# Opening stage of a hybrid scan and expert block: tokens turned plain, modulation products in column halves, gate products behind the quads

**Profiler page.** The page is one execution under the profiler, slowest core; times in us unless marked ns, Lnnn a source line. Parts: engine busy times, 40 slices in busy tenths (PEclk is TensorE's granted clock), DMA queues, the critical chain, the costliest instruction groups (busy, mean ns, idle before and its releaser), DMA issues.

```text
span 1160.7 us, 19226 instructions
## 1 busy us (share of the span) xinstructions
PE 1024.2 (88%) x7030; PEld 617.7 (53%) x7031; DVE 569.4 (49%) x1332; ACT 346.8 (30%) x489; POOL 244.3 (21%) x277
## 2 busy tenths in 40 slices
PE   6899999967999976999995699999999999599980
PEld 1444444423677674455554366666666675366650
DVE  5655877875999984544556122222222222122224
ACT  3715666546544431123222011111111111011113
POOL 3000002131113111001101323232333333223230
PEclk9999999988999988999997799999999999799995
DMA  9821257530231324622225676987646479979938
GB/s 362 304 78 64 91 186 205 145 81 5 65 84 44 71 73 141 245 108 81 84 91 181 227 244 213 332 277 239 213 117 210 106 213 303 342 231 341 309 88 298
DMA packets 104627, 205.84 MB, mean 177 GB/s; under 512 B 9912, under 2 KB 39240, under 8 KB 104208
## 3 DMA queue, kind: packets, MB, share of 16 engines
q1 hardware_dynamic: 87280, 175.66, 43.8%
q0 software_dynamic: 14736, 28.66, 11.1%
q10 hardware_dynamic: 2576, 1.07, 0.5%
HBM read 171.49 MB, written 27.05 MB: 171 GB/s over the span
## 4 chain that ended last, share of the span: by engine, by line
PE 69%; DMA 13%; DVE 12%; ACT 3%; issue 2%; SPq 1%; POOL 0%; POOLq 0%; DVEq 0%; ACTq 0%
DMA arena<-w 10%; PE bank L1627 10%; PE bank L1654 10%; PE bank L1636 9%; PE bank L1401 6%; PE bank L1570 6%; PE bank L1393 6%; PE bank L1373 3%; PE bank L1431 3%; PE bank L1461 3%; PE bank L1525 2%; PE bank L1338 2%; DMA arena<-w_mod 2%; PE bank L1446 1%; PE bank L1448 1%
## 5 line engine op out<-in xcount | busy, mean ns | idle before, releaser
L823 ACT ACT_TABLE_LOAD x40 | 51.3, 1283 | 423.4 <-PE bank L1627 423.4
L1627 PE MATMUL bank<-arena 128*64 128x256 f32 x1280 | 148.5, 386 | 20.8 <-DMA arena<-w 19.5
L1296 DVE TENSOR_TENSOR arena<-arena,bank 128x128 f32<-128x128 f32 x80 | 23.0, 288 | 261.4 <-ACT arena L823 208.6
L1636 PE MATMUL bank<-arena 128*64 128x128 f32 x2560 | 146.6, 273 | 0.0
L1654 PE MATMUL bank<-arena 128*64 128x512 f32 x640 | 146.2, 598 | 0.0
L1636 PEld LDWEIGHTS bank<-arena 128*64 128x64 f32 x2560 | 142.5, 137 | 5.7
L1627 PEld LDWEIGHTS bank<-arena 128*64 128x64 f32 x1280 | 93.3, 139 | 86.9 <-issue 45.9
L1570 PE MATMUL bank<-arena 128*128 128x512 f32 x256 | 113.3, 596 | 1.5 <-DVE arena L1151 1.5
L575 POOL DMA_INDIRECT arena<-normed_tokens,arena x42 | 42.9, 1022 | 292.5 <-DVE arena L1273 259.7
L1654 PEld LDWEIGHTS bank<-arena 128*64 128x64 f32 x640 | 42.4, 136 | 75.2 <-issue 75.2
L1461 PE MATMUL bank<-arena 128*128 128x512 f32 x128 | 63.4, 644 | 17.1 <-ACT arena L677 10.1
(11 more groups left out here) (293 smaller groups left out, 1429.8 us busy)
## 6 DMA issues: line engine op xcount, KB each, us to landing
arena<-w SPq DMA_DIRECT2D x48, 2048.0 KB, 16.8
arena<-w_mod SPq DMA_DIRECT2D x16, 1024.0 KB
arena<-w_mod SPq DMA_DIRECT2D x4, 2048.0 KB, 9.6
arena<-arena SPq DMA_DIRECT2D x16, 288.0 KB, 3.8
arena<-x SPq DMA_DIRECT2D x2, 2048.0 KB, 15.3
arena<-w_in SPq DMA_DIRECT2D x2, 2048.0 KB, 20.6
arena<-w_out SPq DMA_DIRECT2D x4, 1024.0 KB, 13.4
arena<-x SPq DMA_DIRECT2D x8, 512.0 KB, 4.1
```

The lines of the kernel that those rows point to most:

```text
L823: A(sl, banks[0][:, 0:2 * HC], ACT.Silu).then_inc(S4["sl_ready"], 1)
L1627: mm = nc.tensor.matmul(banks[0][TT * g:TT * g + TT, 0:2 * HC], x_block(k), ew1[s_][:, k, 2 * HC * g:2 * HC * g + 2 * HC], start=(k == 0), ...
L1636: mm = nc.tensor.matmul(banks[1 + c][TT * g:TT * g + TT, 0:HC], x_block(k), ew3[s_][:, k, f0:f0 + HC], start=(k == 0), stop=(k == KD - 1))
```

**Old kernel.**

| what | value |
|---|---|
| time, median of 3 | 1162.74 us (1161.52 to 1163.13) |
| profiled execution | 1162.25 us, span 1160.7 us |
| TensorE busy | 1024.2 us (88%) |
| VectorE busy | 569.4 us (49%) |
| ScalarE busy | 346.8 us (30%) |
| GpSimd busy | 244.3 us (21%) |
| chain that ended last | PE 69%, DMA 13%, DVE 12%, ACT 3% |

**Computes.**

```
# x (1, 1024, 1024), ctx (1, 256, 1024), float32
silu_c, silu_cc = silu(c), silu(c_ctx)
mod  = (silu_c  @ w_mod + b_mod)          # 6 x 1024: shift, scale, gate of both sub-layers
modc = (silu_cc @ w_mod + b_mod)
p_lat = (rmsnorm(x,   g1) * (1 + sc1)  + sh1)  @ w_in      # 1024 -> 1536 = u, r, q (512 each)
p_ctx = (rmsnorm(ctx, g1) * (1 + sc1c) + sh1c) @ w_in
s5_lat  = s5_mixer(u_ctx, u_lat, ...)     # two directions, 32 groups of 16 channels, 64 states
lru_lat = rglru_mixer(r_ctx, r_lat, ...) * gelu(q_lat)     # the gate product
x = x + ga1 * (concat(s5_lat, lru_lat) @ w_out)
x = x + ga2 * hier_moe(rmsnorm(x, g2) * (1 + sc2) + sh2)   # 16 experts, top 2 in the top group
out = rmsnorm(x, final_g)
```

**Modification.**

- The tokens are loaded ahead of w_mod. Each latent group is normalised and turned as before, but taken from PSUM by a plain copy; once shift and scale exist, they are applied in SBUF, in place.
- w_mod comes in eight parts of 256 columns in four buffers. Each part's two halves of 128 columns go to two column halves of TensorE (output partitions 0 and 1, and 64 and 65), with one small copy for each half.
- The first 128 columns of w_r are loaded by themselves. The first two r products run before the context tokens are normalised and turned; the product r(1,0) now comes before r(0,2).
- On VectorE the magnitudes move between the fourth and the fifth part's copies, the power ratio ahead of the context's normalisation, and the tables ahead of the VectorE share of the context's evacuations.
- The eight gate products leave the loop over the quads for a loop of their own behind it.
- Some semaphores are shared between stages; their waits are the same in number and place.

```diff
--- before
+++ after
...
@@ -93,11 +93,12 @@
         xT = at(0, KD, NTOK)
         w_u, w_r = at(40, KD, 512), at(56, KD, 512)
-        wmod = [at(74 + 16 * i, KD, 512) for i in range(2)]
+        MC = 8
+        wmod = [at(74 + 8 * i, KD, 256) for i in range(4)]
         xs = at(106, 8, D)
-        xc = at(138, 2, D)
+        xc, junkc = at(106, 2, D), at(114, D)
         junk = at(146, D)
-        mrow = at(195, 2 * D, parts=2)
+        mrow = [arena[ST * h:ST * h + 2, 195 * KB:195 * KB + D] for h in range(2)]
         ph, phc, mag = at(179, 64, 17), at(183.25, 64, 17), at(187.5, 64, 17)
         pt = [at(191.75 + 0.25 * i, 64) for i in range(12)]
...
-            _, grp, k = job
+        count, place, pe_at = {"act": 0, "dve": 0}, {}, {}
...
+        eng_of = lambda grp, k: ("dve", "act")[k % 2 if grp == 2 else int(k in (1, 3, 6))]
+        for grp in range(2):
+            for k in range(KD):
+                planned(("xT", grp, k), eng_of(grp, k))
+        planned(("modcol",), "dve")
+        for grp in range(2):
+            for k in range(KD):
+                planned(("scale", grp, k), eng_of(grp, k))
+        for k in range(KD):
+            planned(("xT", 2, k), eng_of(2, k))
+        for job in [("xT", g, k) for g in range(2) for k in range(KD)] + [("modcol",)] + [("xT", 2, k) for k in range(KD)]:
+            pe_at[job] = len(pe_at) + 1
...
+        def bank_xT(grp, k):
+            return banks[(0, 1, 6, 7)[k % 4] if grp == 2 else k % 4]
+
+        def take_xT(eng, e, grp):
+
             v = int(grp == 2)
             w = P * len(tiles_of(grp))
...
+            for k in range(KD):
+                if eng_of(grp, k) != e:
+                    continue
+                eng.wait_ge(pe_job, pe_at[("xT", grp, k)])
+                dst, src = xT[:, k, 512 * grp:512 * grp + w], bank_xT(grp, k)[:, 0:w]
+                if grp < 2 and e == "act":
+                    ins = nc.scalar.activation(dst, src, ACT.Copy)
+                elif grp < 2:
+                    ins = nc.vector.tensor_copy(dst, src)
+                elif e == "act":
+                    ins = nc.scalar.activation(dst, src, ACT.Identity, bias=shcol[:, k, v:v + 1], scale=sccol[:, k, v:v + 1])
+                else:
+                    ins = nc.vector.tensor_scalar(dst, src, sccol[:, k, v:v + 1], shcol[:, k, v:v + 1], ALU.mult, ALU.add)
+                ins.then_inc(evac[e], 1)
+
+        def scale_xT(eng, e, grp):
+
+            for k in range(KD):
+                if eng_of(grp, k) != e:
+                    continue
+                x_ = xT[:, k, 512 * grp:512 * grp + 512]
+                after_evac(eng, ("xT", grp, k))
+                if e == "act":
+                    ins = nc.scalar.activation(x_, x_, ACT.Identity, bias=shcol[:, k, 0:1], scale=sccol[:, k, 0:1])
+                else:
+                    ins = nc.vector.tensor_scalar(x_, x_, sccol[:, k, 0:1], shcol[:, k, 0:1], ALU.mult, ALU.add)
+                ins.then_inc(evac[e], 1)
...
         pairs_of = ((0,), (1, 2), (3,), (4, 5), (6,), (7,), (), ())
         r_jobs = [("r", m, n) for m in range(4) for n in range(3)]
         u_jobs = [("u", m, n) for m in range(4) for n in range(3)]
-        order = r_jobs[0:6] + [("G", 0)] + r_jobs[6:9] + [("G", 1)] + r_jobs[9:12] + [("G", 2)]
+        order = r_jobs[0:2] + [r_jobs[3], r_jobs[2]] + r_jobs[4:6] + [("G", 0)] + r_jobs[6:9] + [("G", 1)] + r_jobs[9:12] + [("G", 2)]
         for s_ in range(3, 7):
...
+                if c >= 4:
+                    sp.wait_ge(mrow_job, c - 3)
+                sp.dma_start(wmod[c % 4], wm[:, :, 256 * c:256 * c + 256]).then_inc(dm_wmod[c % 4], 16)
             sp.dma_start(sm[:, 0:NSM], t["smalls"]).then_inc(dm_small, 16)
-            load_wmod(0)
-            load_wmod(1)
             xv = t["x"].rearrange("(c j) d -> c j d", j=CH)
-            sp.dma_start(xs[:, 0:4], xv[:, 0:4]).then_inc(dm_x[0], 16)
-            load_wmod(2)
-            sp.dma_start(xs[:, 4:8], xv[:, 4:8]).then_inc(dm_x[1], 16)
-            load_wmod(3)
+            for i in range(2):
+                sp.dma_start(xs[:, 4 * i:4 * i + 4], xv[:, 4 * i:4 * i + 4]).then_inc(dm_x[i], 16)
+            for c in range(MC):
+                load_wmod(c)
+            sp.dma_start(w_r[:, :, 0:P], win[:, :, 512:512 + P]).then_inc(dm_wr_in, 16)
+            sp.wait_ge(pe_job, pe_at[("xT", 1, KD - 1)])
             sp.dma_start(xc, t["ctx"].rearrange("t p d -> p t d")).then_inc(dm_x[2], 16)
-            sp.dma_start(w_r, win[:, :, 512:1024]).then_inc(dm_wr_in, 16)
+            sp.dma_start(w_r[:, :, P:512], win[:, :, 512 + P:1024]).then_inc(dm_wr_rest, 16)
             sp.dma_start(w_u, win[:, :, 0:512]).then_inc(dm_wu, 16)
             wgv = t["wg"].rearrange("p (m b n) -> p m b n", m=4, b=4)
...
-                    ins = nc.scalar.activation(junk, src, ACT.Square, accum_out=ss[:, i:i + 1])
+                    ins = nc.scalar.activation(junk if i < 8 else junkc, src, ACT.Square, accum_out=ss[:, i:i + 1])
                     me.did(ins)
                     me.wait()
                 nc.scalar.nop().then_inc(ss_ready, 1)
+
+            def roots(grp):
                 act.wait_ge(ms_ready, grp + 1)
                 a, b = tiles_of(grp)[0], tiles_of(grp)[-1] + 1
                 nc.scalar.activation(rstd[:, a:b], ss[:, a:b], ACT.Sqrt).then_inc(sd_ready, 1)
-
-
+            squares(0)
+            roots(0)
+            squares(1)
+            take_xT(act, "act", 0)
+            roots(1)
+            take_xT(act, "act", 1)
             act.wait_ge(ph_ready, 1)
             me.did(nc.scalar.activation(ph, ph.bitcast(I32), ACT.Sin, scale=TURN))
             me.did(nc.scalar.activation(phc, phc.bitcast(I32), ACT.Sin, scale=TURN))
             act.wait_ge(mag_in, 1)
             me.wait()
             nc.scalar.activation(mag, mag, ACT.Exp).then_inc(trig_ready, 1)
-            for i, job, e, n in plan:
-                if e != "act":
-                    continue
-                act.wait_ge(pe_job, i + 1)
-                evacuate(act, "act", i, job, n)
+            after_evac(act, ("modcol",))
+            scale_xT(act, "act", 0)
+            scale_xT(act, "act", 1)
+            squares(2)
+            roots(2)
             A = nc.scalar.activation
@@ -703,8 +737,11 @@
             def prepare(func):
                 A(warm, warm, func)
+            for job in order[0:2]:
+                evacuate2(job)
+            take_xT(act, "act", 2)
             act.wait_ge(warm_ready, 1)
-            for job in order:
+            for job in order[2:]:
                 if job[0] == "G":
                     decay(job[1])
...
@@ -883,6 +920,13 @@
             me.did(v.tensor_scalar(fis, r, sgn[:, 1:2], None, ALU.mult))
             v.tensor_copy(fii, r).then_inc(fi_ready, 1)
+        def magnitudes(dve, me):
+
...
@@ -925,6 +969,14 @@
             did(v.tensor_tensor(tmp, nr, aim, ALU.mult))
...
@@ -955,13 +1007,13 @@
             me.did(nc.vector.memset(sgn[0:ST, 1:2], 1.0))
             me.did(nc.vector.memset(sgn[ST:P, 1:2], -1.0))
             me.wait()
-            nc.vector.memset(padt, 0.0).then_inc(pad_zero, 1)
+            me.did(nc.vector.memset(padt, 0.0))
...
                 ins.then_inc(xs_ready, 1)
-                for c in ((0, 1), (2,), (3,))[grp]:
-                    dve.wait_ge(mrow_job, c + 1)
-                    nc.vector.tensor_copy(mrow[:, 512 * c:512 * c + 512], banks[4 + c][0:2, :]).then_inc(mrow_ready, 1)
-
-
-            dve.wait_ge(pe_job, 1)
+
+            def take_mrow(c):
+                dve.wait_ge(mrow_job, c + 1)
+                for h in range(2):
+                    ins = nc.vector.tensor_copy(mrow[h][:, P * c:P * c + P], banks[4 + c % 4][ST * h:ST * h + 2, 0:P])
+                ins.then_inc(mrow_ready, 1)
+            for grp in range(2):
+                normalise(grp)
+                take_xT(dve, "dve", grp)
+            for c in range(4):
+                take_mrow(c)
+            magnitudes(dve, me)
+            for c in range(4, MC):
+                take_mrow(c)
+
+
+            dve.wait_ge(pe_job, pe_at[("modcol",)])
             bm = small("bmod")
-            mc = banks[0][:, 0:32].rearrange("p (m v) -> p m v", v=2)
-            me.did(nc.vector.tensor_tensor(shcol, mc[:, 0:8], bm[:, 0:8].unsqueeze(2).to_broadcast([P, 8, 2]), ALU.add))
-            me.did(nc.vector.tensor_tensor(sccol, mc[:, 8:16], bm[:, 8:16].unsqueeze(2).to_broadcast([P, 8, 2]), ALU.add))
+            for h in range(2):
+                mc = banks[h][:, 0:16].rearrange("p (m v) -> p m v", v=2)
+                for dst, a in ((shcol, 0), (sccol, 8)):
+                    me.did(nc.vector.tensor_tensor(dst[:, h::2], mc[:, a // 2:a // 2 + 4],
+                                                   bm[:, a + h:a + 8:2].unsqueeze(2).to_broadcast([P, 4, 2]), ALU.add))
             me.wait()
             me.did(nc.vector.scalar_tensor_tensor(sccol, sccol, 1.0, small("g1").unsqueeze(2).to_broadcast([P, 8, 2]),
```

(168 more changed lines are left out.)

**Predicted.** The prediction took TensorE to bound the kernel from 57.2 to 239.8 us. From 1162.7 us it took 9.6 for the opening and 0.3 for the gate products, giving 1152.8; it forecast 1153.5 us, range 1148.5 to 1159.5.

**After the run.** The edit hardly moved the run time (-0.28%).

| | time, median (lowest to highest) | ratio to before, 95% interval |
|---|---|---|
| before, beside the changed kernel | 1161.60 us (1159.56 to 1163.27, 18 runs) | |
| changed | 1158.69 us (1155.39 to 1163.06, 18 runs) | 0.9972 [0.9962, 0.9983] |

The change makes the kernel faster by 0.28%, 2.9 us between the medians and 2.0 to 4.4 us by the interval, where 9.2 us had been forecast. The profiled execution took 1157.24 us with a span of 1155.5 us, so it is quicker than most. The changed kernel's runs differ in their mean granted TensorE clock: six of the 18 read 0.948 to 0.950 and took 1155.4 to 1157.2 us, the other twelve read 0.945 to 0.947 and took 1158.0 to 1163.1 us. The profile shown is of the first kind.

What follows compares the result with a forecast made beforehand.

Steps and rivals of the forecast that it cites:

- The new opening: Opening up to the third full r product: that product starts at 61.5 us against 71.1, which leaves 9.6 us.
- the landing of w_mod: Opening: the six w_mod parts after the second token group's turn end at 41 us.
- the turn of the tokens: Opening: the second token group is turned at 30 us, its normalisation waiting for VectorE and ScalarE in turn.
- the first two r products: End of the opening: they start near 45 us, take 13.9 us and end at 59.4 us.
- The gate products: Quads: 1.06 us each from VectorE, 8.5 us together, of which 0.3 us was counted as saved.
- TensorE bounds the stretch of projections: From 57.2 to 239.8 us TensorE is busy 181.5 of 182.6 us, so an earlier start passes whole to the quads.
- Column halves overlap: Modulation products in the opening: paired column halves make a pass 57 ns, so one of eight parts costs 1.8 us.
- this risk: Opening: idle stretches on TensorE may lower its clock; for this 1153.5 us was taken instead of the summed 1152.8.
- The context's turn between the products: After the first two r products: about 2 us, so the third full r product starts at 61.5 us.
- The tie: Quads: TensorE works without a gap from one readout table's end to the last lift; VectorE only ties with it.
- The moved gate products cost nothing behind the quads: Behind the quads: VectorE waits for the GLU anyway, so the moved products add no time.

**Why the prediction was wrong.**

**Main cause.** The new opening was credited with 9.6 us. Three of its terms were too small (the landing of w_mod, the turn of the tokens, the first two r products), so the third r product starts at 68.05 us where 61.5 had been forecast, 3.0 us earlier than before and not 9.6. By itself the opening delivers 1.7 us: with the gate products put back into the loop over the quads, the kernel took 1160.50 us against 1162.03, ratio 0.9985 [0.9974, 0.9996]. The gate products had been credited with 0.3 us: moved alone, they gave 1159.66 us, ratio 0.9969 [0.9959, 0.9980], 3.6 us less, mostly because GpSimd no longer slows a product of VectorE. The gain fell short because of the opening; the miss on the gate products goes the other way.

**TensorE bounds the stretch of projections, so an earlier start is passed on: right, up to the quads.** The trace has 3.0 us of gain at the third r product and still 3.9 us at the last lift of the first quad's first round (284.19 us against 288.12). Beyond the quads the sum took the gain for whole as well, and there it is not. With the new opening alone, the trace is 4.9 us ahead at the last quad and 3.4 us at the start of the GLU. TensorE's same 65 instructions between the two take 19.6 us at a mean granted clock of 0.65, where they took 18.1 us at 0.72.

**Column halves overlap, 1.8 us for a part: right.** It measured 1.83 us.

**The last w_mod part is done at 41 us: wrong, 45.9 us.** The sum took the six parts behind the second token group as if all had been there. TensorE waited 0.58 and 2.29 us for them. Four buffers are released by TensorE in its fixed order, which puts part 2 behind the second group's turn, and the transfers stood nearly still at 25.5 us and from 32 to 36 us. With seven buffers for w_mod instead of four the wait was gone, the r products started at 47.31 us instead of 50.04, and the kernel took 1155.35 us instead of 1158.69.

**The second group is turned at 30 us: wrong, 32.05 us.** The estimate had no term for a slow TensorE. The first group's 32 transposes took 5.71 us, the second group's 3.71 us, because TensorE had stood idle until 18.5 us. With 24 transposes of the identity ahead of them, whose results are not used, they took 3.99 us, and the second group was turned at 30.62 us. The Trainium skill ("TensorE: Matmul & The Clock Gate", Part 1, "What's actually happening") says that an idle array stands at the lower of its two clocks and rises only once it has been kept busy. The pace of the trace agrees: weight loads of 230 ns (median) in the first group against 141 in the second. The granted clock printed for this stretch, 1.00, says nothing against it, as the trace has no clock record before 22.7 us.

**The first two r products take 13.9 us: wrong, 15.65 us.** TensorE had next to nothing to do between 45.9 and 50.0 us, and the products began at a granted clock of 0.50. The prediction named this risk, and allowed 0.7 us for it. With 32 more such transposes over that gap, the two products took 13.90 us. Both fillings together brought the kernel to 1153.60 us, 0.9919 [0.9904, 0.9933] of the kernel before. In the old opening the token transposes filled this place and the r products began at full clock. (The forecast's own sum has a slip here: 45 us and 13.9 us make 58.9, not 59.4.)

**The context's turn between the products costs about 2 us: right,** 2.4 us from the end of the second product to the start of the third.

**The gate products save only 0.3 us in the quads, since TensorE and VectorE tie there: wrong, 3.6 us.** The tie was read rightly: with the products gone, VectorE waits for TensorE's lift instead, 0.84 us in the second quad, and the periods that gain by it gain 0.08 us each, 0.3 us in all. What the sum lacked was GpSimd. It starts its two products for the next quad when VectorE has built a table. Counted back from VectorE's 1280-wide product between two SBUF operands, that is 4.7 us now and was 3.9 us before. Before, its second product ran 0.86 us into that product, which took 2.2 us instead of 1.49 in four of eight quads; now it ends 0.04 us into it. Of the 3.5 us that the loop lost in the traces, these four products are 2.8 us, the tie is 0.3 us, and 0.4 us lie in one lift of TensorE that took 2.99 us instead of 3.36. With the gate products left in the loop, but GpSimd's second product cut to an eighth, all eight took 1.49 us and the loop 141.2 us, against 145.1 before and 141.5 in the changed kernel; 1.0 us of that is again the one lift, 2.37 us there. So the overlap is the main cause, and the amount of VectorE's work is worth the 0.3 us of the forecast. The Trainium skill ("SBUF — State Buffer", "Who interferes with whom") has a VectorE instruction with two SBUF inputs contend with a GpSimd instruction that reads SBUF, and one with at most one SBUF input, outside the two-port modes, not. The traces agree: eight products that read one operand from PSUM took 3.82 us beside GpSimd and, in the last quad, where GpSimd had nothing to do, 1.68 and 2.12 us for four each.

**The moved gate products cost nothing behind the quads: right.** With them moved alone, the stretch from the last quad's product to the start of the GLU, where they now stand, took 18.0 us against 18.1 before, and the rest of the kernel 1156.3 - 449.7 = 706.6 us against 1160.7 - 453.5 = 707.2 us.

**What stays open.** The two parts alone give 1.7 and 3.6 us, together 3.3 us by the ratio; the intervals allow a sum, but do not show one. The trace of the changed kernel is 6.0 us ahead at the start of the GLU and 5.2 us at the end, more than the median of its runs, and it is one of the runs with a mean granted clock of 0.948 or more. With the new opening 12 of 18 runs read 0.947 or less, and 6 of 12 with the gate products back in the loop; of 25 runs of the kernel before three did, and none of 8 with the gate products moved alone. So the new opening seems to cost clock in many of its runs, which would account for the median falling short of the trace; where, no trace shows, and why the opening of a kernel should decide it stays open too (with seven buffers 1 run of 6, with TensorE kept busy none of 6). From the start of the GLU on all these kernels have the same work, yet that stretch took between 706.6 and 709.6 us in their traces.

**What to carry to other kernels.**

When work is moved ahead in a fixed order, check which buffers that order releases, and when: a transfer split in more parts can stall where its buffers wait behind unrelated work (here 2.9 us of waiting, none with seven buffers). An opening that leaves TensorE idle pays twice, once for the wait and again in the pace of what follows; price the first work after a gap at the slow pace, and see whether the work that was moved away had kept the clock up. Follow a gain to the end of the kernel before counting it whole: 1.5 us of this one were gone before the GLU, in instructions that nobody had changed. Before calling two engines tied, look at what the earlier arrival of one releases on a third.

**What the runs showed of the hardware.**

- GpSimd and VectorE delay each other in both directions, and in both cases the one that began later took the delay. A VectorE product of 1280 columns between SBUF operands went from 1.49 to 2.21 us over an overlap of 0.86 us, while GpSimd's kept its 2.32 us. A GpSimd product of the same width went from 2.33 to 3.09 us over an overlap of 0.89 us with a VectorE product, which kept its 1.05 us.
- A granted clock of 1.00 at the start of a trace need not be a reading. The changed kernel's trace has its first clock record at 22.7 us, and ahead of it the table prints 1.00. The pace of equal instructions tells the clock there, and it fits the records. In four kernels with the new opening the first record stands at 19.5, 21.9, 22.7 and 23.7 us, and the first group's 32 transposes, begun between 18.3 and 18.8 us, took 3.99, 5.45, 5.71 and 6.26 us.
- The w_mod parts of 256 columns (1 KB runs) moved at 348 to 353 GB/s, the tokens at 387 to 391 GB/s; the kernel before, with w_mod in parts of 512 columns beside context and w_in, moved 403 GB/s from 25.3 to 36.6 us.
